# SSD stage of a two-layer hybrid trunk: every fourth head's weights multiplied with the masked products by VectorE instead of GpSimd

## The chip, the cores and the metric

The kernel runs on one core of a Trainium2 chip. The metric is the device time of one execution in microseconds. The engines are TensorE (PE, with its weight loads PEld), VectorE (DVE), ScalarE (ACT), GpSimd (POOL) and SyncE (SP), which here issues the DMAs.

## The reference, cut to what matters

Two layers over 256 latent and 256 context tokens of width 1024. Layer 0 mixes with an mLSTM and a bidirectional Mamba-2 SSD, layer 1 with RWKV-7; each ends with a mixture of 16 experts. The change is in the SSD scan of layer 0, whose core per chunk, head and direction is:

```
acum = cumsum(dt * a)                                   # per head
seg  = exp(where(causal, acum[:, None] - acum[None, :], -inf))
mmat = einsum('bcjgn,bcsgn->bcjsg', cc, bc)[..., None] * seg
y    = einsum('bcjsgr,bcsgrp->bcjgrp', mmat, x)         # inside a chunk
y    = y + einsum(cc, h_prev) * exp(acum)               # carried from the chunk before
h    = exp(a_end) * h + s_loc                           # the state
```

## The kernel before, in words

The program is a row of stages with a barrier between them: start, projection, mLSTM, SSD (`stage_ssd`), output projection (`stage_out`), mixture of experts, then layer 1. The output projection's weights but for the first slab, and all expert weights of layer 0, are issued by SyncE only in their own stages.

`stage_ssd` works on chunks of 128 tokens, four of them (`NT`), and on 32 units (`UNITS`): unit u is direction u // 16 and head u % 16. Each unit holds its four 128x128 blocks of weights as one tile `e[:, u % 4]` of 128x512; there are four such buffers (`EXPS`), and four PSUM banks for the products. Every engine has its own list of instructions in program order; semaphores tie them together:

- ScalarE, for each unit: four Relu instructions (L1096), the differences of the cumulated decays, which wait until TensorE has read the buffer four units before (`s_in`), then one exponential over 128x512 (L1104, `s_ex`). The Relus of unit u + 1 stand ahead of the exponential of unit u.
- GpSimd, for each unit: the product of `e` with the masked products `gm` (L1134, `s_w`), 128x512 by 128x512, both in SBUF. Between them stand, after given units, ten multiplications of 128x1024: inputs times dt (L1124, after units 1, 5, 9 and 11) and times the chunk's weights (L1147, after units 0, 3, 7, 12, 15 and 19).
- TensorE, for each unit: waits for the product (`s_w`), then four matmuls of `e` with the inputs (L1203, `s_in`; eight rows in the trace, since each f32 matmul is two). After given units come `local` (L1182, a chunk's own state) and `cross` (L1189, the carried part, which reads the state `hst`): `cross` after units 5, 7, 9, 11, 13 and 14, and again after 19, 21, 23, 25, 27 and 28.
- VectorE, for each unit: adds the product in PSUM to the output (L1015, `add_intra`, 128x256). After units 3, 4, 7, 9, 11 and 13 (and 17, 18, 21, 23, 25 and 27) it makes a state: a multiplication of two SBUF inputs (L1024) and an addition that reads PSUM (L1026), or a copy (L1031) for the first. After units 6, 8, 10, 12, 14 and 15 (and 20, 22, 24, 26, 28 and 29) it adds the carried part: a multiplication that reads PSUM (L1038) and an addition of two SBUF inputs (L1040).

TensorE may be up to four units ahead of VectorE's additions (`s_out`). After the last unit VectorE and ScalarE gate and norm the output, TensorE turns it, and the stage ends near 603 us.

Of the kernel before, what the change touches and what calls it, by code (L numbers as in the profile page):

```python
# [14 lines left out]
ALU = mybir.AluOpType  # L15
# [16 lines left out]
SS_HG = SS_H // SS_G  # L32
# [894 lines left out]
def stage_ssd(g, wo):  # L927
    nc, a = g.nc, g.a
    HW = SS_HG * SS_HD
    RING, EXPS = 8, 4  # L930
    ROW = lambda d, h: 32 * d + h
    ORDER = ((0, 1, 2, 3), (1, 0, 3, 2))
    UNITS = [(d, h) for d in range(2) for h in range(SS_H)]
# [7 lines left out]
    with ExitStack() as ctx:  # L941
# [5 lines left out]
        gm = sb("ss_gmask", [P, 2, SS_G, NT, P])  # L947
        e = sb("ss_exp", [P, EXPS, NT, P])
# [16 lines left out]
            "xp", "gated", "squares", "roots", "normed", "y_transposed", "y_out_v", "silu"))  # L965
        s_loc, s_int, s_h, s_ya = ([g.sem(f"ss_{n}{gr}") for gr in GROUPS] for n in ("local_state", "inter", "state", "inter_added"))
        s_bc = [g.sem(f"ss_acum_spread{i}") for i in range(RING)]
        s_rl = g.sem("ss_relu")
        hd = lambda x: x.rearrange("p (h k) -> p h k", h=SS_H)
        by_head = lambda x, c, d: x[:, c, 32 * d:32 * d + SS_H].rearrange("p (h o) -> p h o", o=1).broadcast_to([P, SS_H, SS_HD])  # L970
        XOUT = lambda k: xs[:, k // 2, 512 * (k % 2):512 * (k % 2) + 512] if k < 8 else bt[:, 2 * (k - 8):2 * (k - 8) + 2, :]
# [1 line left out]
        with nc.Block() as block:  # L973
# [13 lines left out]
            def _(dve):  # L987
# [21 lines left out]
                def add_intra(u):  # L1009
                    d, h = UNITS[u]  # L1010
                    dve.wait_ge(s_in, u + 1)
                    if u >= SS_H:
                        dve.wait_ge(s_out, u - SS_H + 1)
                    y = ys[:, :, h * SS_HD:(h + 1) * SS_HD]
                    dve.tensor_tensor(y, g.ps[u % EXPS][:, 0:NT * SS_HD].rearrange("p (c k) -> p c k", c=NT), y, ALU.add).then_inc(s_out, 1)  # L1015
# [4 lines left out]
                def state(d, k, gr):  # L1020
                    c = ORDER[d][k]
                    if k:
                        dve.wait_ge(s_int[gr], 3 * d + k)
                        dv.step(dve, dve.tensor_tensor(heads(hst[:, gr, :]), heads(hst[:, gr, :]), spread(eae, c, d, gr), ALU.mult))  # L1024
                        dve.wait_ge(s_loc[gr], 3 * d + k + 1)
                        dve.tensor_tensor(hst[:, gr, :], hst[:, gr, :], g.ps[4 + gr][:, :], ALU.add).then_inc(s_h[gr], 1)  # L1026
                    else:
                        if d:
                            dve.wait_ge(s_int[gr], 3)
                        dve.wait_ge(s_loc[gr], 3 * d + k + 1)  # L1030
                        dve.tensor_copy(hst[:, gr, :], g.ps[4 + gr][:, :]).then_inc(s_h[gr], 1)  # L1031
                    dve.wait_ge(s_h[gr], 3 * d + k + 1)
# [10 lines left out]
                dve.wait_ge(s_einc, 2)  # L1043
                dve.wait_ge(s_yd, SS_H)
                for u in range(len(UNITS)):
                    add_intra(u)
                    if u in STATE:
                        state(*STATE[u])
                    if u in CADD:
                        cross(u, *CADD[u])  # L1050
# [70 lines left out]
            @block.gpsimd  # L1121
            def _(pool):
                def xdt(d, t):
                    pool.tensor_tensor(hd(xd[:, d, t, :]), hd(xs[:, t, :]), by_head(dtcol, t, d), ALU.mult).then_inc(s_xd1, 1)  # L1124

                pool.wait_ge(s_colc, 2)
                pool.wait_ge(s_tpv, 3)
                pool.wait_ge(s_tpa, 7)
                xdt(0, 2)
                xdt(0, 3)  # L1130
                pool.wait_ge(s_gm, 4)
                for u, (d, h) in enumerate(UNITS):
                    pool.wait_ge(s_ex, u + 1)
                    pool.tensor_tensor(e[:, u % EXPS, :, :], e[:, u % EXPS, :, :], gm[:, d, h // SS_HG, :, :], ALU.mult).then_inc(s_w, 1)  # L1134
                    if u in XD:
                        xdt(1, XD[u])
                    if u in XP:
                        dd, k = XP[u]
                        c = ORDER[dd][k]
                        if (dd, k) == (0, 0):  # L1140
                            pool.wait_ge(s_colc, 3)
                            pool.wait_ge(s_xd0, 2)
                            pool.wait_ge(s_tp, 10)
                        if (dd, k) == (1, 0):
                            pool.wait_ge(s_xd1, 2 + NT)
                            pool.wait_ge(s_yd, SS_H)
                        pool.tensor_tensor(hd(XPS[dd][:, c, :]), hd(xd[:, dd, c, :]), by_head(wcol, c, dd), ALU.mult).then_inc(s_xp, 1)  # L1147

            @block.tensor
            def _(pe):  # L1150
                for gr in range(SS_G):
                    for c in range(NT):
                        mm = pe.matmul(g.ps[gr][:, c * P:(c + 1) * P], g.xc[:, 8 + gr, c * P:(c + 1) * P], g.xc[:, 10 + gr, c * P:(c + 1) * P], start=True, stop=True)
                    mm.then_inc(s_g, 1)
                for k in range(10):
                    if k >= 6:
                        pe.wait_ge(s_tpa, k - 5)
                    for i in range(4):
                        if k < 8:
                            src = g.xc[:, 4 * (k % 2) + i, (k // 2) * P:(k // 2 + 1) * P]  # L1160
                        else:
                            c = 2 * (k - 8) + i // 2
                            src = g.xc[:, 8 + i % 2, c * P:(c + 1) * P]
                        mm = pe.transpose(g.ps[2 + k % 6][:, i * P:(i + 1) * P], src, g.ident[:, :])
                    mm.then_inc(s_tp, 1)
                pe.wait_ge(s_rows, 32)
                pe.wait_ge(s_bd, 1)
                pe.wait_ge(s_gm, 4)
                pe.wait_ge(s_tpv, 1)
                pe.wait_ge(s_tpa, 5)  # L1170
                cols = lambda bank, src: [pe.transpose(g.ps[bank][:, 48 * c:48 * c + 48], src[:, c * P:(c + 1) * P], g.ident[0:48, 0:48]) for c in range(NT)][-1]
                cols(0, nac).then_inc(s_col, 1)
                cols(1, g.dt).then_inc(s_col, 1)
                pe.matmul(g.ps[6][:, 0:192], g.ones[0:48, :], bd[:, :, :].rearrange("p c r -> p (c r)"), start=True, stop=True).then_inc(s_ae, 1)
                cols(7, wend).then_inc(s_col, 1)

                def local(d, k, gr):
                    c = ORDER[d][k]
                    pe.wait_ge(s_xp, 3 * d + k + 1)
                    if 3 * d + k:  # L1180
                        pe.wait_ge(s_h[gr], 3 * d + k)
                    pe.matmul(g.ps[4 + gr][:, :], bt[:, c, gr * SS_N:(gr + 1) * SS_N], XPS[d][:, c, gr * HW:(gr + 1) * HW], start=True, stop=True).then_inc(s_loc[gr], 1)  # L1182

                def cross(d, k, gr):
                    c = ORDER[d][k]
                    pe.wait_ge(s_h[gr], 3 * d + k)
                    if 3 * d + k >= 2:
                        pe.wait_ge(s_ya[gr], 3 * d + k - 1)
                    pe.matmul(g.ps[6 + gr][:, :], g.xc[:, 10 + gr, c * P:(c + 1) * P], hst[:, gr, :], start=True, stop=True).then_inc(s_int[gr], 1)  # L1189

                pe.wait_ge(s_tpv, 3)
                pe.wait_ge(s_tpa, 7)
                pe.wait_ge(s_colc, 2)
                pe.wait_ge(s_ae, 1)
                for u, (d, h) in enumerate(UNITS):
                    pe.wait_ge(s_w, u + 1)
                    if h == 0:
                        pe.wait_ge(s_xd0, 2)
                        pe.wait_ge(s_xd1, 2 + 4 * d)
                    if u >= EXPS:  # L1200
                        pe.wait_ge(s_out, u - EXPS + 1)
                    for c in range(NT):
                        mm = pe.matmul(g.ps[u % EXPS][:, c * SS_HD:(c + 1) * SS_HD], e[:, u % EXPS, c, :], xd[:, d, c, h * SS_HD:(h + 1) * SS_HD], start=True, stop=True)  # L1203
                    mm.then_inc(s_in, 1)
                    if u in CROSS:
                        cross(*CROSS[u])
                    if u in LOCAL:
                        local(*LOCAL[u])
                pe.wait_ge(s_out, len(UNITS))
                for gr in GROUPS:  # L1210
                    pe.wait_ge(s_ya[gr], 6)
                for t in range(NT):
                    pe.wait_ge(s_n, 2 * (t + 1))
                    for c in range(DC):
                        mm = pe.transpose(g.ps[c][:, t * P:(t + 1) * P], ys[:, t, c * P:(c + 1) * P], g.ident[:, :])
                        if t == NT - 1:
                            mm.then_inc(s_t2, 1)
# [60 lines left out]
class ExpertWeights:  # L1278

    PER = 6  # L1280
    UNITS = PER * NE
# [1539 lines left out]
```

## Time and profile before

| | us |
|---|---|
| median of 3 runs | 2783.97 (2779.38 to 2784.66) |
| the profiled execution | 2779.9, its span 2777.8 |
| PE busy | 2348.6 (85%) |
| DVE busy | 795.6 (29%) |
| ACT busy | 527.6 (19%) |
| POOL busy | 316.6 (11%) |
| GpSimd's product L1134 | 32 instructions, from 512.11 to 581.42 us of the span |
| the 32 units, first exponential to last addition | 511.34 to 590.29 |

The shares are means over some 2800 us in which most stages are filled by matmuls or by the stream of weights. The edited work lies in 80 us of it, and is read from its own stretch.

### The profile page before, as it was taken

The numbers are of one execution on the slowest core, as the hardware profiler recorded it, in microseconds if no ns is written. First come the engines' busy times: TensorE is split into PE (matmuls) and PEld (weight loads), VectorE is DVE, ScalarE is ACT, GpSimd is POOL, SyncE is SP. The second block draws the span as 40 slices with busy tenths as digits, with TensorE's granted clock in tenths as the row PEclk, the third lists the DMA queues.
The fourth block names the chain that finished last, engine by engine and source line by source line (L and its number), as shares of the span: only waits on it lengthen the run. The fifth ranks groups of instructions, "written<-read, shape, count | busy, mean of one in ns | idle before, by whom it ended". The sixth has DMA issues, their size and how long they took to land. (4 is left out here: it accounts for less than half of the span.)

```text
span 2777.8 us, 41426 instructions
## 1 busy us (share of the span) xinstructions
PE 2348.6 (85%) x18063; PEld 1187.6 (43%) x18063; DVE 795.6 (29%) x1627; ACT 527.6 (19%) x1110; POOL 316.6 (11%) x480
## 2 busy tenths in 40 slices
PE   7999985679698888788859958999987988878887
PEld 3333444544443333333324437888873332222222
DVE  2005517551321111111152025777633111001101
ACT  2001214750200000000030024444421000000001
POOL 0000000620000000000041006353410000000000
PEclk9999998789799999999979978999988999999999
DMA  8656110330599999999931243323229999999997
GB/s 293 258 219 236 65 60 1 105 147 10 209 421 424 424 424 424 424 424 424 423 114 46 78 138 74 53 47 71 41 72 370 422 424 424 424 424 424 424 424 304
DMA packets 204804, 709.31 MB, mean 255 GB/s; under 512 B 90460, under 2 KB 125076, under 8 KB 148432
## 3 DMA queue, kind: packets, MB, share of 16 engines
q1 hardware_dynamic: 204096, 706.45, 65.0%
q8 instruction: 143, 2.34, 0.4%
q14 instruction: 37, 0.30, 0.0%
q10 hardware_dynamic: 528, 0.22, 0.0%
HBM read 689.49 MB, written 17.12 MB: 254 GB/s over the span
## 5 line engine op out<-in xcount | busy, mean ns | idle before, releaser
L1640 PE MATMUL bank<-moe_w,moe_xT 128*64 128x512 f32 (+3 forms) x2568 | 530.8, 564 | 137.9 <-DMA moe_w<-in_exp_w 137.9
L1640 PEld LDWEIGHTS bank<-moe_w,moe_xT 128*32 128x32 f32 (+1 forms) x2568 | 165.8, 123 | 500.9 <-issue 340.6
L1667 PE MATMUL bank<-moe_w,moe_hidT 128*32 128x512 f32 (+1 forms) x1166 | 272.7, 600 | 12.0 <-ACT moe_hidT L1708 9.2
L1738 DVE TENSOR_TENSOR moe_silu<-bank,moe_silu 64x512 f32<-64x512 f32 (+3 forms) x96 | 61.9, 644 | 694.3 <-ACT moe_silu L1701 694.3
L1701 ACT ACTIVATE moe_silu<-bank 64x512 f32<-64x512 f32 (+3 forms) x96 | 53.0, 553 | 984.7 <-PE bank L1640 984.7
L1751 DVE COPY moe_rows<-bank 32x512 f32<-32x512 f32 x96 | 65.8, 686 | 374.6 <-PE bank L1667 373.8
L1781 POOL TENSOR_TENSOR moe_xn<-moe_xn,moe_w 128x1024 f32<-128x1024 f32 x6 | 18.1, 3011 | 1340.9 <-ACT moe_w L1717 1340.9
L504 PE MATMUL bank<-w_slab,mixT 128*128 128x512 f32 x384 | 167.9, 595 | 1.2 <-PE bank L504 1.2
L1667 PEld LDWEIGHTS bank<-moe_w,moe_hidT 128*32 128x32 f32 (+1 forms) x1166 | 89.0, 123 | 171.0 <-issue 160.4
L1901 PE MATMUL bank<-mixture,rw_slab 128*128 128x512 f32 (+1 forms) x384 | 143.6, 527 | 4.5 <-PE bank L1901 3.7
L501 PE MATMUL bank<-mixT,w_slab 128*128 128x512 f32 x320 | 143.6, 603 | 2.5 <-DVE mixT L571 2.5
L1640 PE MATMUL bank<-x_res,moe_xT 128*64 128x512 f32 (+3 forms) x504 | 103.5, 559 | 24.1 <-DMA x_res<-in_exp_w 24.1
L504 PEld LDWEIGHTS bank<-w_slab,mixT 128*128 128x128 f32 x384 | 72.0, 190 | 97.2 <-issue 93.9
L1364 PE MATMUL bank<-wo_slab,mixT 128*128 128x512 f32 x240 | 103.8, 593 | 1.8 <-DMA wo_slab<-in_ab_w_out 1.8
L1901 PEld LDWEIGHTS bank<-mixture,rw_slab 128*128 128x128 f32 x384 | 71.0, 190 | 77.2 <-issue 63.9
L501 PEld LDWEIGHTS bank<-mixT,w_slab 128*128 128x128 f32 x320 | 60.0, 192 | 85.2 <-issue 80.8
L1640 PEld LDWEIGHTS bank<-x_res,moe_xT 128*64 128x64 f32 (+1 forms) x504 | 33.3, 125 | 93.3 <-issue 66.6
L1364 PEld LDWEIGHTS bank<-wo_slab,mixT 128*128 128x128 f32 x240 | 45.5, 190 | 59.5 <-issue 56.4
L1667 PE MATMUL bank<-x_res,moe_hidT 128*64 128x512 f32 (+1 forms) x242 | 60.3, 610 | 3.9 <-ACT moe_hidT L1708 2.3
L1606 PEld LDWEIGHTS bank<-moe_pick,moe_xn 128*128 128x128 f32 x384 | 48.4, 203 | 25.5 <-issue 25.5
L1606 PE MATMUL bank<-moe_pick,moe_xn 128*128 128x128 f32 x384 | 54.1, 295 | 5.3 <-PEq L1434 5.3
L1203 PE MATMUL bank<-ss_xdt,ss_exp 128*128 128x64 f32 x256 | 39.4, 310 | 20.6 <-POOL ss_exp L1134 20.6
(491 smaller groups left out, 3066.2 us busy)
## 6 DMA issues: line engine op xcount, KB each, us to landing
moe_w<-in_exp_w SPq DMA_DIRECT2D x320, 1408.0 KB, 28.5
x_res<-in_exp_w SPq DMA_DIRECT2D x64, 1408.0 KB, 35.3
o_gate<-in_ada_w SPq DMA_DIRECT2D x27, 1024.0 KB, 6.4
w_slab<-in_ab_w_in SPq DMA_DIRECT2D x22, 1024.0 KB, 9.4
z_gate<-in_ada_w SPq DMA_DIRECT2D x13, 1024.0 KB, 6.5
mixT<-ss_rows SPq DMA_DIRECT2D x32, 256.0 KB, 3.3
x_inv_and_t<-x_blocks SPq DMA_DIRECT2D x32, 256.0 KB, 4.8
wo_slab<-in_ab_w_out SPq DMA_DIRECT2D x15, 512.0 KB, 9.8
```

Of the source, the lines that this page charges most:

```text
L501: mm = pe.matmul(ps[:, :], slab[:, n % RING, dc, m * P:(m + 1) * P], g.hT[:, dc, :], start=(dc == 0), stop=(dc == DC - 1))
L504: mm = pe.matmul(ps[:, :], g.hT[:, dc, m * P:(m + 1) * P], slab[:, n % RING, dc, :], start=(dc == 0), stop=(dc == DC - 1))
L1203: mm = pe.matmul(g.ps[u % EXPS][:, c * SS_HD:(c + 1) * SS_HD], e[:, u % EXPS, c, :], xd[:, d, c, h * SS_HD:(h + 1) * SS_HD], start=True, s ...
L1364: mm = pe.matmul(g.ps[2 * n + h][:, :], src[:, k, t * P:(t + 1) * P], wo.slabs[k][:, 512 * h:512 * h + 512], start=(k == 0), stop=(k == kc ...
L1606: mm = pe.matmul(g.ps[7 if i else FIRST_BANK[q]][:, (k * ns + n) * P:(k * ns + n + 1) * P], xn[:, 2 * n + j, c * P:(c + 1) * P], sel[:, n, ...
L1640: mm = pe.matmul(g.ps[k][64 * m:64 * m + M, 0:hi - lo], xg[:, i % 2, j, c, :], w[:, (2 * m + r) * FF + lo:(2 * m + r) * FF + hi], start=(c ...
L1667: mm = pe.matmul(g.ps[5 + m][64 * m:64 * m + M, :], hidt[:, c, :], w[:, at:at + 512], start=(c == 0), stop=(c == FC - 1))
L1701: act.activation(hid[:, lo:hi], g.ps[k][0:M, 0:hi - lo], ACT.Silu).then_inc(s_s, 1)
L1738: ins = dve.tensor_tensor(hid[:, lo:hi], g.ps[k][64:64 + M, 0:hi - lo], hid[:, lo:hi], ALU.mult)
L1751: ins = dve.tensor_copy(oe[32 * j:32 * j + 32, n, i, 512 * m:512 * m + 512], g.ps[5 + m][64 * m + 32 * n:64 * m + 32 * n + 32, :])
L1781: pool.tensor_tensor(acc[:, n, :], acc[:, n, :], gain[:, 1 if t < 2 else 0, :], ALU.mult).then_inc(s_tg, 1)
L1901: mm = pe.matmul(g.ps[k % 8][0:rows, 0:T - lo], lhs, mix[:, n % 2, c, lo:T], start=(c == 0), stop=(c == DC - 1))
```

## The change

`BY_VECTOR` are the units 3, 7, 11, ... 31. Their products leave GpSimd's loop (the 128x1024 multiplications after them stay where they are) and stand in VectorE's loop, two units ahead of the addition of the same unit: at the head of step u VectorE multiplies for unit u + 2, after a wait for that unit's exponential. TensorE waits for the new semaphore `s_wv` at those units, and for a lower count of `s_w` at the others.

```diff
-        s_rl = g.sem("ss_relu")
+        s_rl, s_wv = g.sem("ss_relu"), g.sem("ss_weights_vector")
+        BY_VECTOR = [u for u in range(len(UNITS)) if u % 4 == 3]
+        weighed = lambda eng, u: eng.wait_ge(s_wv, BY_VECTOR.index(u) + 1) if u in BY_VECTOR else eng.wait_ge(s_w, u + 1 - sum(v < u for v in BY_VECTOR))
...
                 for u in range(len(UNITS)):
+                    if u + 2 in BY_VECTOR:
+                        d, h = UNITS[u + 2]
+                        dve.wait_ge(s_gm, 4)
+                        dve.wait_ge(s_ex, u + 3)
+                        dve.tensor_tensor(e[:, (u + 2) % EXPS, :, :], e[:, (u + 2) % EXPS, :, :], gm[:, d, h // SS_HG, :, :], ALU.mult).then_inc(s_wv, 1)
                     add_intra(u)
...
                 for u, (d, h) in enumerate(UNITS):
-                    pool.wait_ge(s_ex, u + 1)
-                    pool.tensor_tensor(e[:, u % EXPS, :, :], e[:, u % EXPS, :, :], gm[:, d, h // SS_HG, :, :], ALU.mult).then_inc(s_w, 1)
+                    if u not in BY_VECTOR:
+                        pool.wait_ge(s_ex, u + 1)
+                        pool.tensor_tensor(e[:, u % EXPS, :, :], e[:, u % EXPS, :, :], gm[:, d, h // SS_HG, :, :], ALU.mult).then_inc(s_w, 1)
...
                 for u, (d, h) in enumerate(UNITS):
-                    pe.wait_ge(s_w, u + 1)
+                    weighed(pe, u)
```

VectorE's order from the first state to the addition of unit 7, before. `ss_y` with banks 0 to 3 are the additions of the units (bank u % 4), `ss_tmp` and the next row the carried part, `ss_state` the state; the numbers behind the names are those of the buffers:

```order
L1031 COPY ss_state_142<-bank5 128x512
L1015 TENSOR_TENSOR ss_y_129<-bank1,ss_y_129 128x4x64
L1015 TENSOR_TENSOR ss_y_129<-bank2,ss_y_129 128x4x64
L1038 TENSOR_TENSOR ss_tmp_143<-bank6,ss_einc_138 128x512
L1040 TENSOR_TENSOR ss_y_129<-ss_tmp_143,ss_y_129 128x512
L1015 TENSOR_TENSOR ss_y_129<-bank3,ss_y_129 128x4x64
```

And after (the same lines stand two to eight further down in the changed file):

```order
L1033 COPY ss_state_142<-bank5 128x512
L1052 TENSOR_TENSOR ss_exp_132<-ss_exp_132,ss_gmask_131 128x512
L1017 TENSOR_TENSOR ss_y_129<-bank1,ss_y_129 128x4x64
L1017 TENSOR_TENSOR ss_y_129<-bank2,ss_y_129 128x4x64
L1040 TENSOR_TENSOR ss_tmp_143<-bank6,ss_einc_138 128x512
L1042 TENSOR_TENSOR ss_y_129<-ss_tmp_143,ss_y_129 128x512
L1017 TENSOR_TENSOR ss_y_129<-bank3,ss_y_129 128x4x64
```

Unit 7's product (the row that writes `ss_exp`) stands ahead of the addition of unit 5 (bank 1).

GpSimd's order from the product of unit 6 to that of unit 13, before:

```order
L1134 TENSOR_TENSOR ss_exp<-ss_exp,ss_gmask 128x512 x2
L1147 TENSOR_TENSOR conv_out<-ss_xdt,ss_wcol 128x1024
L1134 TENSOR_TENSOR ss_exp<-ss_exp,ss_gmask 128x512 x2
L1124 TENSOR_TENSOR ss_xdt<-ss_x,ss_dtcol 128x1024
L1134 TENSOR_TENSOR ss_exp<-ss_exp,ss_gmask 128x512 x2
L1124 TENSOR_TENSOR ss_xdt<-ss_x,ss_dtcol 128x1024
L1134 TENSOR_TENSOR ss_exp<-ss_exp,ss_gmask 128x512
L1147 TENSOR_TENSOR ss_x<-ss_xdt,ss_wcol 128x1024
```

And after:

```order
L1142 TENSOR_TENSOR ss_exp<-ss_exp,ss_gmask 128x512
L1155 TENSOR_TENSOR conv_out<-ss_xdt,ss_wcol 128x1024
L1142 TENSOR_TENSOR ss_exp<-ss_exp,ss_gmask 128x512 x2
L1131 TENSOR_TENSOR ss_xdt<-ss_x,ss_dtcol 128x1024
L1142 TENSOR_TENSOR ss_exp<-ss_exp,ss_gmask 128x512
L1131 TENSOR_TENSOR ss_xdt<-ss_x,ss_dtcol 128x1024
L1142 TENSOR_TENSOR ss_exp<-ss_exp,ss_gmask 128x512
L1155 TENSOR_TENSOR ss_x<-ss_xdt,ss_wcol 128x1024
```

The products of units 7 and 11 are gone, and each 128x1024 multiplication behind them follows the product of the unit before at once.

## Rows read from the trace of the kernel before

**Rows 1.** Timeline of SyncE's queue, 600 to 740: start, us, what, count.
```profile
603.24 7.77 SPq L1329 DMA_DIRECT2D wo_slab<-in_ab_w_out  x15
...
722.96 4.50 SPq L1305 DMA_DIRECT2D moe_w<-in_exp_w  x8
```

**Rows 2.** Busy us (instructions) per engine by stretch; stretch, length, then PEclk, DMA share, GB/s.
```profile
core 0: us, PE busy (x) PEld busy (x) DVE busy (x) ACT busy (x) POOL busy (x), PEclk, DMA share, GB/s
512.00:529.00 17.00, 13.25 (x61) 10.56 (x62) 3.74 (x8) 13.03 (x38) 16.74 (x12) 0.65 0.38 121
529.00:548.00 19.00, 14.36 (x69) 8.85 (x69) 17.41 (x21) 13.21 (x38) 19.00 (x12) 0.91 0.37 115
548.00:563.00 15.00, 13.55 (x73) 9.82 (x73) 8.51 (x16) 12.10 (x35) 13.85 (x11) 0.89 0.38 117
563.00:583.00 20.00, 14.65 (x81) 10.41 (x81) 19.03 (x25) 18.68 (x43) 13.10 (x11) 0.98 0.12 39
```

**Rows 3.** Waits, 529 to 563: who waited for whom, us, times, longest.
```profile
PE bank L1203 <- POOL ss_exp L1134: 6.1, 6, 1.5
```

**Rows 4.** TensorE: unit 13, carried 13, 14, unit 20, carried 28; in brackets idle, releaser.
```profile
547.15 1.97 PE L1203 MATMUL bank<-ss_xdt,ss_exp 128*128 128x64 f32 x8 [0.55 <-POOL ss_exp L1134]
548.91 2.02 PE L1189 MATMUL bank<-ss_state,conv_out 128*128 128x512 f32 x2
...
551.87 1.08 PE L1189 MATMUL bank<-ss_state,conv_out 128*128 128x512 f32 x2
...
561.85 1.10 PE L1203 MATMUL bank<-ss_xdt,ss_exp 128*128 128x64 f32 x8 [1.06 <-POOL ss_exp L1134]
...
582.74 2.08 PE L1189 MATMUL bank<-ss_state,conv_out 128*128 128x512 f32 x2 [3.44 <-DVE ss_state L1026]
```

**Rows 5.** Timeline of VectorE, 563 to 590: states 21 and 27, addition 29, last carried sum.
```profile
565.32 1.43 DVE L1024 TENSOR_TENSOR ss_state<-ss_state,ss_eae 128x512 f32<-128x512 f32 x1
...
580.66 1.30 DVE L1024 TENSOR_TENSOR ss_state<-ss_state,ss_eae 128x512 f32<-128x512 f32 x1
...
586.51 0.42 DVE L1015 TENSOR_TENSOR ss_y<-bank,ss_y 128x256 f32<-128x256 f32 x1 [1.84 <-PE bank L1203]
...
587.77 0.69 DVE L1040 TENSOR_TENSOR ss_y<-ss_tmp,ss_y 128x512 f32<-128x512 f32 x1
```

**Rows 6.** Timeline of VectorE, units 5 to 11.
```profile
527.51 0.42 DVE L1015 TENSOR_TENSOR ss_y<-bank,ss_y 128x256 f32<-128x256 f32 x1
529.37 0.42 DVE L1015 TENSOR_TENSOR ss_y<-bank,ss_y 128x256 f32<-128x256 f32 x1 [1.43 <-PE bank L1203]
...
530.62 1.38 DVE L1040 TENSOR_TENSOR ss_y<-ss_tmp,ss_y 128x512 f32<-128x512 f32 x1
...
542.81 1.30 DVE L1024 TENSOR_TENSOR ss_state<-ss_state,ss_eae 128x512 f32<-128x512 f32 x1
544.15 0.69 DVE L1026 TENSOR_TENSOR ss_state<-ss_state,bank 128x512 f32<-128x512 f32 x1
```

**Rows 7.** Timeline of GpSimd, single instructions: units 6, 7, 8, then 23, 31.
```profile
526.89 1.28 POOL L1134 TENSOR_TENSOR ss_exp<-ss_exp,ss_gmask 128x512 f32<-128x512 f32 x1
528.32 1.27 POOL L1134 TENSOR_TENSOR ss_exp<-ss_exp,ss_gmask 128x512 f32<-128x512 f32 x1 [0.15 <-ACT ss_exp L1104]
529.55 1.91 POOL L1147 TENSOR_TENSOR conv_out<-ss_xdt,ss_wcol 128x1024 f32<-128x1024 f32 x1
531.41 1.72 POOL L1134 TENSOR_TENSOR ss_exp<-ss_exp,ss_gmask 128x512 f32<-128x512 f32 x1
...
564.93 1.27 POOL L1134 TENSOR_TENSOR ss_exp<-ss_exp,ss_gmask 128x512 f32<-128x512 f32 x1 [0.67 <-ACT ss_exp L1104]
...
579.70 1.72 POOL L1134 TENSOR_TENSOR ss_exp<-ss_exp,ss_gmask 128x512 f32<-128x512 f32 x1
```

**Rows 8.** Timeline of ScalarE: unit 7's exponential.
```profile
527.63 0.61 ACT L1104 ACTIVATE ss_exp<-ss_exp 128x512 f32<-128x512 f32 x1
```

**Rows 9.** Busy us by stretch, as rows 2: the stretch at the low clock.
```profile
546.00:551.00 5.00, 4.45 (x13) 2.81 (x13) 3.35 (x5) 2.46 (x7) 5.00 (x4) 0.50 0.15 56
```

## The prediction

> **What bounds the kernel now.** The profiled execution took 2779.9 us, 2777.8 of it the span. I read four things. First, what follows the edited stage. The SyncE queue issues the fifteen remaining slabs of the output weights only at 603.24, behind the stage's barrier, and the expert weights only at 722.96, behind the output projection [rows 1]. Nothing of the long stream of weights runs beside the edited stage, so a microsecond won or lost before 590 moves the whole rest: the exchange is one for one.
>
> Second, the table of stretches inside the stage [rows 2]. From 529 to 548 GpSimd is busy 19.00 of 19 us and VectorE 17.41. From 563 to 583 VectorE is busy 19.03 of 20, ScalarE 18.68 and GpSimd only 13.10. Only from 512 to 529 (VectorE 3.74 of 17) and from 548 to 563 (8.51 of 15) does VectorE have room. So "GpSimd is full, VectorE has 29% busy time" is true of the page and false of the place.
>
> Third, who waits: from 529 to 563 TensorE waited for GpSimd's products 6.1 us in six waits [rows 3]. That is the gain on offer there. Near the end it is VectorE that is waited for: the last carried product starts at 582.74 after 3.44 us of waiting for a VectorE state [rows 4].
>
> Fourth, single instructions of the two engines that trade work. A VectorE multiplication or addition of 128x512 whose inputs both lie in SBUF takes 0.69 us when GpSimd is silent, at 587.77 [rows 5]. Beside GpSimd it takes 1.38 at 530.62, 1.30 at 542.81 [rows 6], 1.43 at 565.32 and 1.30 at 580.66 [rows 5]. GpSimd's product takes 1.28 at 526.89, 1.27 at 528.32, and 1.72 where VectorE got in just ahead, at 531.41 and 579.70 [rows 7]. At 530.62 VectorE ends at 532.00, which is GpSimd's end of 529.55 + 1.91 = 531.46 plus about 0.5. The two do not share: one waits until the other's instruction ends. Of VectorE's 0.69, GpSimd pays 1.72 - 1.27 = 0.45. VectorE pays whatever is left of GpSimd's instruction, up to 1.9 us. VectorE's additions that read PSUM stay at 0.42 throughout [rows 6].
>
> **The change part by part.** It takes eight products off GpSimd (units 3, 7, ... 31), each 1.23 us from start to start (528.32 to 529.55), and puts eight on VectorE, each ahead of the addition of the unit two before. The product is of the form that waits for the port, so each costs VectorE 0.61 (0.69 less the usual overlap) to 0.69 + 1.9 = 2.6 us, and GpSimd 0.45 where it meets it. The new wait, VectorE for the unit's exponential, has the additions, states and carried parts of two units queued behind it.
>
> Units 0 to 6: TensorE is at the low granted clock here (0.65 over the stretch [rows 2]) and ScalarE waits for it. VectorE has room. Unit 3's product pushes GpSimd's unit 2 by 0.45, later absorbed by ScalarE. I take 0, with 0.4 as the end.
>
> Units 7 to 13 are the core. Unit 7's exponential ends at 527.63 + 0.61 = 528.24 [rows 8]. GpSimd's product of unit 6 ends at 528.17. With unit 7's product (528.32) gone, the 1.91 us multiplication behind it starts there and holds the port until about 530.05 [rows 7]. So VectorE, which stood ready at 527.85 after addition 5 began at 527.51 [rows 6], does unit 7's product at 530.05 to 530.7, and addition 5 only after it: 3.1 late. Of this the 1.43 of idle before addition 6 [rows 6] takes back half, 1.6 late. From here I lay both queues end to end, with the durations above and the port given in turn. VectorE's waits are now for whole GpSimd instructions: carried sum of unit 6 ends 533.6 (before 532.00); state product of unit 7 ends 536.0 (533.68); carried sum of unit 8 ends 539.6 (537.2). Then unit 11's product has to wait until 540.6 for the port, ends 541.3, and the state product of unit 9 ends at 543.6 (538.9). The state of unit 11 is complete at 549.6, where it was 544.15 + 0.69 = 544.84 [rows 6]: 4.8 late. GpSimd meanwhile runs ahead: unit 13's product ends at 544.6 and TensorE no longer waits for it (547.15, 0.55 [rows 4]). But TensorE's carried product of unit 13 (548.91 [rows 4]) needs that state: it moves to 549.6. The next one, of unit 14, needs the state of unit 13, behind unit 15's product: it moves from 551.87 [rows 4] to 554.2. The stretch costs +2.4. Bounds: 0, if the port gives way sooner and the cover (TensorE's slow products of 1.97 and 2.02 us [rows 4], which hid the old lateness) holds; +4.8, if nothing of the lateness is taken back.
>
> Units 14 to 20: GpSimd again paces TensorE. At 561.85 TensorE waits 1.06 [rows 4] for unit 20, whose product stands behind unit 19's product and a 1.9 us multiplication. Unit 19's product is gone, the one ahead of it too (unit 15), and the 1.06 goes. What is late next is VectorE, which has 6.5 us of room in this stretch [rows 2]: -1.1.
>
> Units 21 to 31: VectorE sets the pace. Units 23 and 27 add 0.61 to 1.35 each, 1.2 to 2.7. Taken back: the 0.74 that the state product at 565.32 waited for GpSimd's unit 23 (564.93 [rows 7]), and the 0.61 that the one at 580.66 waited for unit 31 (579.70). Unit 31's own product falls into VectorE's 1.84 us of idle before addition 29 at 586.51 [rows 5], cover enough for 0.69; without it, it would cost that. Sum -0.15 to +1.35: I take +0.6, nearer to the clean 0.69, since GpSimd is only two thirds busy here.
>
> Sum: 0 + 2.4 - 1.1 + 0.6 = +1.9 us.
>
> The granted clock adds noise of its own. TensorE stood idle about 3.4 us before 582.74 and went on at the low clock: there the carried product took 2.08, where 551.87 shows 1.08 [rows 4]. The low clock from 546 to 551 (0.50 [rows 9]) began after waits of at most 1.5 us [rows 3]. After the change such a wait (here of some 4 us, ahead of unit 13's carried product) lies elsewhere, and one more or less slow stretch of three or four groups of products is 3 us either way.
>
> On moving work between these two engines, the Trainium skill ("Perfetto Trace Analysis", Optimizing Scalar/DVE Operations) has a rule that speaks against this change: since they share an SBUF read port, offloading between them might not help. The rows bear the sharing out, 1.72 against 1.27. By the rule the sum would be 0 gain. By the port's own account in the rows it would be a gain: each moved product holds it 0.45 and not 1.23, 8 x 0.78 = 6.2 us less. My +1.9 lies beyond both, because the queue that gets the work is the full one.
>
> **The rivals.** (1) GpSimd's relief reaches the end. For it: TensorE's 6.1 us of waiting for GpSimd [rows 3]. Against: VectorE's 17.41 of 19. It would give -6.1 and -0.6 at the end, about 2773. (2) Slower: VectorE's queue becomes the path from unit 7 to the end and never gets its lateness back. The place is 548 to 563; it decides if VectorE shows under 1 us of idle there, where it had 6.5. Then 4.8 stays, units 15, 19, 23 and 27 add about 1.3 each, the two waits taken back give 1.35: 4.8 + 5.2 - 1.35 = +8.7, 2788.6 on the profiled base. For it: three of its four stretches were full of port waits; against: the room itself. (3) The moved product does not wait for the port, always 0.69, because its operands are plain rows of 512. Then units 7 to 13 cost under 1 and the whole is -1 to -3. Against: the state product at 542.81 is of the same two-input kind. (4) The change does not do what it says: unit 7's product would have to come late anyway, behind VectorE's other work, so that TensorE waits for VectorE in GpSimd's stead at each fourth unit, 8 x 0.5 at most, +4; that is inside the range.
>
> **How the numbers follow.** My forecast (+1.9, -1 to +5 with the clock) 0.72; rival 3 0.10; rival 4 0.05; rival 2 0.09; rival 1 0.04. The profiled execution gives 2779.9 + 1.9 = 2781.8. It lies 4.1 under the median of the three runs, which fall in a low and a high place (2779.38 and 2784.66). The median of new runs can lie in either: 2781.8 to 2785.9, of which I take 2784.5. The range has to hold both places and the slow stretch of the clock, 2779.4 - 1 to 2784.7 + 6: 2778.5 to 2790.5, with the rest of rivals 1 and 2 outside. A measurement of this kernel can tell about 0.2% (5.6 us) from no change. Faster by more needs rival 1 in full: 0.04. Slower by more is rival 2 and a little of the forecast's upper end: 0.10. Same 0.86.
>
> **What would show it.** Right: GpSimd's busy time falls by about 10 us less a few extensions to 1.72, VectorE's rises by 8 to 12. Of the eight new products most last over 1.2 us, and the one of unit 7 starts near 530. Addition 5 starts near 530.7 where it was 527.51. TensorE waits for a VectorE state ahead of unit 13's or 14's carried product, and no longer for unit 20. VectorE still has idle time between 550 and 565. The last addition ends within 3 us of 592. Wrong: new products of 0.69 throughout (rival 3), no idle on VectorE after 550 (rival 2), or a TensorE that never waits for a VectorE state before unit 21 (rival 1).

## The result, and the profile after

| | before | after |
|---|---|---|
| median of 20 runs each, us | 2782.30 | 2787.06 |
| lowest to highest | 2778.46 to 2788.24 | 2781.25 to 2794.77 |
| ratio, 95% interval | | 1.0014 [1.0008, 1.0020] |
| span of the profiled execution | 2777.8 | 2783.1 |
| last addition of a unit ends, us of the span | 590.29 | 594.33 |
| TensorE begins the output projection | 603.29 | 607.27 |

The change costs 3.9 us [2.2, 5.6] by the ratio of the record; the two medians lie 4.8 apart. The forecast was +1.9 and, at 0.86, no change beyond 0.2%; the sign and the place were right, the size half of what came. Of the 5.3 us between the two spans, 4.0 are won or lost before 607.27, which is the edited stage. The other 1.3 lie behind it, where the two programs are the same.

The stretches answer to [rows 2]; columns as there.

```profile
512.00:529.00 17.00, 13.05 (x61) 10.38 (x62) 4.97 (x9) 12.78 (x38) 16.09 (x11) 0.65 0.40 116
529.00:548.00 19.00, 13.62 (x64) 9.14 (x64) 18.34 (x20) 11.75 (x34) 18.86 (x11) 0.91 0.34 110
548.00:563.00 15.00, 11.41 (x58) 8.20 (x56) 11.42 (x17) 10.00 (x30) 6.15 (x5) 0.89 0.23 81
563.00:583.00 20.00, 17.30 (x88) 12.29 (x88) 17.05 (x26) 16.29 (x47) 10.13 (x9) 0.91 0.22 73
```

From 529 to 548 VectorE went from 17.41 to 18.34 of 19 us, and did less in them (20 instructions where it did 21). From 548 to 563 the relieved engine is idle: GpSimd 6.15 of 15 us where it had 13.85. TensorE did 58 matmul rows there, not 73.

VectorE's timeline of units 5 to 13, and the product of unit 19, answers to [rows 6] (start, us, engine, line, what; L1052 is the new product, L1017 an addition, L1026 and L1028 a state, L1042 a carried sum):

```profile
528.45 2.12 DVE L1052 TENSOR_TENSOR ss_exp<-ss_exp,ss_gmask 128x512 f32<-128x512 f32 x1 [0.90 <-ACT ss_exp L1111]
530.49 0.74 DVE L1017 TENSOR_TENSOR ss_y<-bank,ss_y 128x256 f32<-128x256 f32 x2
...
533.97 1.93 DVE L1026 TENSOR_TENSOR ss_state<-ss_state,ss_eae 128x512 f32<-128x512 f32 x1
...
539.48 1.65 DVE L1052 TENSOR_TENSOR ss_exp<-ss_exp,ss_gmask 128x512 f32<-128x512 f32 x1
541.05 0.41 DVE L1017 TENSOR_TENSOR ss_y<-bank,ss_y 128x256 f32<-128x256 f32 x1
541.38 2.05 DVE L1026 TENSOR_TENSOR ss_state<-ss_state,ss_eae 128x512 f32<-128x512 f32 x1
...
548.68 0.69 DVE L1028 TENSOR_TENSOR ss_state<-ss_state,bank 128x512 f32<-128x512 f32 x1
...
561.82 1.96 DVE L1052 TENSOR_TENSOR ss_exp<-ss_exp,ss_gmask 128x512 f32<-128x512 f32 x1 [1.17 <-ACT ss_exp L1111]
```

An instruction worth 0.69 us takes 2.12, 1.93, 1.65 and 2.05 here. GpSimd's side shows why: the 1.90 us multiplication started at 528.11 and ends at 530.01, and only then does unit 7's product run, to 530.57.

```profile
528.11 1.90 POOL L1155 TENSOR_TENSOR conv_out<-ss_xdt,ss_wcol 128x1024 f32<-128x1024 f32 x1
...
540.53 2.35 POOL L1155 TENSOR_TENSOR ss_x<-ss_xdt,ss_wcol 128x1024 f32<-128x1024 f32 x1
...
551.56 1.64 POOL L1142 TENSOR_TENSOR ss_exp<-ss_exp,ss_gmask 128x512 f32<-128x512 f32 x1 [3.46 <-ACT ss_exp L1111]
...
560.11 1.27 POOL L1142 TENSOR_TENSOR ss_exp<-ss_exp,ss_gmask 128x512 f32<-128x512 f32 x1 [5.23 <-ACT ss_exp L1111]
```

The last two rows are the other half of the story: GpSimd waits 3.46 and 5.23 us for exponentials. ScalarE in turn waits for TensorE, and TensorE for a VectorE state (ScalarE's row first, then TensorE's, which answer to [rows 4]):

```profile
558.23 1.28 ACT L1103 ACTIVATE ss_exp<-mixT,ss_accol 128x128 f32<-128x128 f32 x4 [4.95 <-PE bank L1211]
```

```profile
544.21 1.93 PE L1197 MATMUL bank<-ss_state,conv_out 128*128 128x512 f32 x2 [1.92 <-DVE ss_state L1028]
...
549.42 1.13 PE L1197 MATMUL bank<-ss_state,conv_out 128*128 128x512 f32 x2
...
554.53 2.01 PE L1197 MATMUL bank<-ss_state,conv_out 128*128 128x512 f32 x2 [3.14 <-DVE ss_state L1028]
556.33 2.71 PE L1211 MATMUL bank<-ss_xdt,ss_exp 128*128 128x64 f32 x16
...
563.84 1.10 PE L1211 MATMUL bank<-ss_xdt,ss_exp 128*128 128x64 f32 x8 [1.29 <-DVE ss_exp L1052]
564.78 2.00 PE L1197 MATMUL bank<-ss_state,conv_out 128*128 128x512 f32 x2
566.57 1.80 PE L1211 MATMUL bank<-ss_xdt,ss_exp 128*128 128x64 f32 x8
```

These are the carried products of units 11, 13 and 14, units 15 and 16, unit 19, the carried product of unit 19, and unit 20. The chain reads: TensorE stands 3.14 us at the carried product of unit 14. Unit 15's matmuls are queued behind it and do not release their buffer. So ScalarE cannot begin the Relus of unit 19 and GpSimd has nothing to multiply. TensorE goes on at the low clock (2.01 and 2.00, against 1.08 in [rows 4]). Unit 20 starts at 566.57, where it was 561.85. From 529 to 563 TensorE waited 6.1 us for GpSimd's products before ([rows 3]); after the change it waits there 6.5 us for VectorE's states and 2.0 for VectorE's products.

### The profile page after: what moved, and what is told of

Its sections match the earlier page's. It is cut to its first block and busy times, and to the rows that moved or that the text cites. A ratio compares the mean times of both kernels' runs of the same rounds, so it can differ in the third digit from the quotient of the medians.

```text
span 2783.1 us, 41431 instructions
## 1 busy us (share of the span) xinstructions
PE 2346.4 (84%) x18063; PEld 1186.6 (43%) x18063; DVE 808.8 (29%) x1635; ACT 527.6 (19%) x1110; POOL 309.2 (11%) x472
## 5 line engine op out<-in xcount | busy, mean ns | idle before, releaser
L1211 PE MATMUL bank<-ss_xdt,ss_exp 128*128 128x64 f32 x256 | 40.0, 314 | 18.8 <-POOL ss_exp L1142 14.9
```

## The experiments

All times are differences against the kernel before, from the ratio with its 95% interval, times 2783 us. "Port excess" is worked out for each profile from the groups of VectorE's instructions with two SBUF inputs in the stage (the carried sums, the state products and the new products, 505 to 597 us): their busy time less 0.69 us for each. "Stage" is read from the one profiled execution of each kernel: from its first exponential to the start of the output projection, 91.95 us in the kernel before (511.34 to 603.29), as a difference. A stretch of the stage that is the same program in two of these profiles took the same time within 0.4 us, up to the point where the edits differ (from the first exponential to the carried product of unit 14: before 40.53, e1 40.59, e10 40.54; the change 43.36, e2 43.37; e4 40.11, e9 39.75). e1 to e4 ran on one chip and e5 to e11 on another, each beside the kernel before.

| kernel | difference, us | stage, us | port excess, us |
|---|---|---|---|
| before | 0 | 0 | 10.0 over 20 |
| the change | +3.9 [2.2, 5.6] | +4.2 | 13.7 over 28 |
| e1: direction 1 only | -0.6 [-3.6, 2.2] | -1.2 | 9.8 over 24 |
| e2: direction 0 only | +4.7 [1.4, 7.8] | +4.4 | 13.9 over 24 |
| e3: second operand in PSUM | -1.4 [-4.2, 1.1] | 0.0 | 8.4 over 20 |
| e4: one unit ahead | -4.7 [-7.0, -2.2] | -3.4 | 8.7 over 28 |
| e5: units 11 and 15 only | +3.3 [1.1, 5.8] | +3.2 | 11.8 over 22 |
| e6: before, six buffers | -0.8 [-4.7, 2.8] | -4.0 | 10.3 over 20 |
| e7: the change, six buffers | +1.4 [-1.1, 3.6] | +2.7 | 14.7 over 28 |
| e8: one ahead, six buffers | +2.8 [0.3, 5.3] | +3.6 | 13.4 over 28 |
| e9: one ahead, direction 0 | -0.8 [-3.6, 1.7] | -0.9 | 11.8 over 24 |
| e10: one ahead, direction 1 | -3.6 [-6.1, -1.1] | -3.3 | 8.1 over 24 |
| e11: one ahead, PSUM | -2.8 [-5.3, -0.3] | -3.9 | 7.5 over 20 |

Every stage difference lies within the interval of its kernel, so what is won or lost in the stage reaches the end one for one, as far as these intervals can tell.

### e1 and e2: which units cost

```diff
-        BY_VECTOR = [u for u in range(len(UNITS)) if u % 4 == 3]
+        BY_VECTOR = [u for u in range(SS_H, len(UNITS)) if u % 4 == 3]
```

and for e2

```diff
-        BY_VECTOR = [u for u in range(len(UNITS)) if u % 4 == 3]
+        BY_VECTOR = [u for u in range(SS_H) if u % 4 == 3]
```

> Only units 19, 23, 27 and 31 go to VectorE. Theory A (VectorE's new products wait for the shared port and hold up the states and additions behind them, which costs where GpSimd is never silent, that is units 7 to 15): GpSimd is silent a third of the time here, so the cost is -1 to +1.5 us against the kernel before, and the stage's last addition ends within 1.5 us of 590.3. Theory B (each product costs the same wherever it stands): half of the change's +3.9, about +2 us.

> Only units 3, 7, 11 and 15 go to VectorE. Theory A: nearly the whole cost stays, +2.5 to +5 us against the kernel before; the state of unit 11 complete near 549.4, as after the change. Theory B: about +2 us.

Measured: e1 -0.6, e2 +4.7. Four products where GpSimd is full cost all of it, and four where it has pauses cost nothing that can be told. Each interval alone still holds the +2 of an equal price for every product; the 5.3 us between two kernels that move as many products is what speaks against it, and so do the profiles (-1.2 and +4.4). In e2's profile the output projection starts at 607.03, as after the change, and the state of unit 11 is complete at 548.87. One sign of e1 was missed: its last addition ends at 588.18, 2.1 us before 590.3 and not within 1.5.

### e3: the same place and size, without the port

```diff
-                        dve.tensor_tensor(e[:, (u + 2) % EXPS, :, :], e[:, (u + 2) % EXPS, :, :], gm[:, d, h // SS_HG, :, :], ALU.mult).then_inc(s_wv, 1)
+                        dve.tensor_tensor(e[:, (u + 2) % EXPS, :, :], e[:, (u + 2) % EXPS, :, :], g.ps[3][:, 256:384].rearrange("p (o j) -> p o j", o=1).broadcast_to([P, NT, P]), ALU.mult).then_inc(s_wv, 1)
```

> As after the change, but VectorE's second operand is a block in PSUM, so the eight products have one SBUF input (the masked products are left out for these units; the work's size and place are the same). Theory A, the port: each product takes 0.69 us, GpSimd is not held up by them, and the kernel is 1.5 to 3 us faster than before. Rival C (the place in the queue and the wait for ScalarE's exponential do the harm, not the port): still +2 to +4 us.

Measured: -1.4. The kernel is 5.3 us faster than the change by the ratios and 4.1 by the profiles, though the products stand in the same place and VectorE still waits 3.5 us in three waits for exponentials. The gain of 1.5 to 3 us over the kernel before is not shown: the interval reaches to +1.1, and the stage of the profile is as long as before. The eight products last 686 to 689 ns:

```profile
L1052 DVE TENSOR_TENSOR ss_exp<-ss_exp,bank x8: 686/686/689, 518.5 to 585.5; 128x512 f32<-128x512 f32 x8
...
  ACT ss_exp L1111: 3.5, 3
```

After the change the same row reads:

```profile
L1052 DVE TENSOR_TENSOR ss_exp<-ss_exp,ss_gmask x8: 691/941/2118, 517.5 to 589.7; 128x512 f32<-128x512 f32 x8
...
  ACT ss_exp L1111: 3.5, 3
```

So the wait for ScalarE, the same 3.5 us in both, is not what costs. The waiting for the port is (on both engines: GpSimd's 35 instructions of the stage also fell, from 57.2 to 55.9 us). (The interval of the change begins at +2.2, above e3's +1.1.) The profile says where: e3 begins the carried product of unit 14 39.26 us after the first exponential, the change 43.36, the kernel before 40.53. Behind that point e3 loses what the change loses, which the runs with six buffers take up below. Not all of the port excess is in the new products (9.7 us busy for eight, 4.2 too many): the state products, which nobody edited, went from 9.7 to 11.4 us. The carried sums went the other way, from 14.1 to 11.9.

```profile
L1026 DVE TENSOR_TENSOR ss_state<-ss_state,ss_eae 128x512 f32<-128x512 f32 x8 | 11.4, 1422 | 0.0
L1052 DVE TENSOR_TENSOR ss_exp<-ss_exp,ss_gmask 128x512 f32<-128x512 f32 x8 | 9.7, 1210 | 3.7 <-ACT ss_exp L1111 3.5
```

### e4, e9, e10 and e11: one unit ahead

```diff
-                    if u + 2 in BY_VECTOR:
-                        d, h = UNITS[u + 2]
+                    if u + 1 in BY_VECTOR:
+                        d, h = UNITS[u + 1]
                         dve.wait_ge(s_gm, 4)
-                        dve.wait_ge(s_ex, u + 3)
+                        dve.wait_ge(s_ex, u + 2)
```

and in the product's operands `(u + 1) % EXPS` for `(u + 2) % EXPS`. e9 and e10 restrict `BY_VECTOR` as e2 and e1 do, e11 takes e3's operand.

> As after the change, but each product stands one unit ahead of its addition instead of two, so behind the state or carried part of the step before. Rival C (harm from standing ahead of work that is ready): back to the time before, -1 to +1 us, with no VectorE wait for an exponential. Theory A with the port alone: +2.5 us or more.

Measured: -4.7 [-7.0, -2.2], which neither account had. Both gave this version no gain, and it is faster than both kernels. Its products still use the port (691 to 1903 ns, 3.5 us too many for the eight), yet the whole port excess fell to 8.7 us over 28 instructions, from 13.7 for the same 28. The busy time of all three groups fell: 11.1, 9.0 and 7.9 us, against 11.9, 9.7 and 11.4. To find where the gain is, the two directions were run apart.

> One unit ahead, only units 3, 7, 11 and 15. If the gain of the version one unit ahead comes from the stretch where GpSimd was full, nearly all of its 4.7 us is here: -3 to -5 us against the kernel before. If it is the sum of both directions, about -2.

> One unit ahead, only units 19, 23, 27 and 31. GpSimd is not the bound here: -1 to +1 us by the first reading, about -2 if both directions share the gain.

> All eight products one unit ahead, with the second operand in PSUM (the masked products are left out for these units). If the port still costs there, this is 1 to 3 us faster than the version one unit ahead, -5.5 to -8 us against the kernel before; if it no longer does, the same -4 to -5.5.

Measured: e9 -0.8, e10 -3.6, e11 -2.8. I had placed the gain in direction 0, where GpSimd was full. The times alone do not say where it is, since the intervals of e9 and e10 overlap; the profiles put it in direction 1 (stage -0.9 in e9, -3.3 in e10, -3.4 in e4). e10's profile shows it. VectorE from 565 to 583:

```profile
565.01 0.68 DVE L1026 TENSOR_TENSOR ss_state<-ss_state,ss_eae 128x512 f32<-128x512 f32 x1
...
566.45 1.68 DVE L1052 TENSOR_TENSOR ss_exp<-ss_exp,ss_gmask 128x512 f32<-128x512 f32 x1
...
569.29 0.69 DVE L1042 TENSOR_TENSOR ss_y<-ss_tmp,ss_y 128x512 f32<-128x512 f32 x1
...
573.05 0.69 DVE L1042 TENSOR_TENSOR ss_y<-ss_tmp,ss_y 128x512 f32<-128x512 f32 x1
...
578.82 0.68 DVE L1026 TENSOR_TENSOR ss_state<-ss_state,ss_eae 128x512 f32<-128x512 f32 x1
```

In [rows 5] the same kinds take 1.43 and 1.30: here all eight state products and carried sums of this stretch last 0.68 or 0.69. GpSimd makes room for them:

```profile
566.32 1.26 POOL L1142 TENSOR_TENSOR ss_exp<-ss_exp,ss_gmask 128x512 f32<-128x512 f32 x1 [2.23 <-ACT ss_exp L1111]
568.07 1.27 POOL L1142 TENSOR_TENSOR ss_exp<-ss_exp,ss_gmask 128x512 f32<-128x512 f32 x1 [0.48 <-ACT ss_exp L1111]
571.26 1.28 POOL L1142 TENSOR_TENSOR ss_exp<-ss_exp,ss_gmask 128x512 f32<-128x512 f32 x1 [1.93 <-ACT ss_exp L1111]
```

Every fourth product is gone from GpSimd and leaves a pause of about 2 us. After the change it leaves such pauses too (2.23 and 1.77 us before the products at 579.12 and 582.16), so the pauses alone are not what sets this order apart. What is gained at the end can be read on TensorE, which met the last state after 3.44 us of waiting before ([rows 4], 582.74), and now after 0.78 at 580.28 and at the full clock:

```profile
580.28 1.12 PE L1197 MATMUL bank<-ss_state,conv_out 128*128 128x512 f32 x2 [0.78 <-DVE ss_state L1028]
581.24 1.89 PE L1211 MATMUL bank<-ss_xdt,ss_exp 128*128 128x64 f32 x16
```

e11 takes the port away from the new products of this version and is no faster (-2.8 against -4.7, intervals overlapping; stage -3.9 against -3.4). What I expected of e11 if the port still cost, 1 to 3 us, did not come. That their port waits are off the path is not shown by this: in its profile e11 is 2.8 us ahead of e4 at the carried product of unit 19 and loses 2.1 of it up to that of unit 28, at a lower granted clock (0.91 against 1.00 from 563 to 583). That the two engines' instructions fall into each other's pauses when the product stands one unit ahead is what these rows show. Why just this order falls so, and whether it would after another edit, was not isolated.

### e5: does it have to begin with unit 7?

```diff
+        BY_VECTOR = [11, 15]
```

> Only units 11 and 15 go to VectorE, two units ahead; unit 7 and its wait for the exponential stay out. If the port waits of the full stretch are enough (theory A), +1.5 to +4 us against the kernel before. If the lateness had to begin with unit 7 (my step of 3.1 us at the addition of unit 5), under +1 us.

Measured: +3.3. Unit 7's wait for the exponential is not needed. Two products in the full stretch cost as much as eight, within the intervals (stage +3.2 against +4.2). Both last 1.64 us, and the state product behind the first has 2.05 us as after the change:

```profile
537.57 1.64 DVE L1052 TENSOR_TENSOR ss_exp<-ss_exp,ss_gmask 128x512 f32<-128x512 f32 x1
539.13 0.41 DVE L1017 TENSOR_TENSOR ss_y<-bank,ss_y 128x256 f32<-128x256 f32 x1
539.47 2.05 DVE L1026 TENSOR_TENSOR ss_state<-ss_state,ss_eae 128x512 f32<-128x512 f32 x1
```

### e6, e7 and e8: the ring of four buffers

```diff
-    RING, EXPS = 8, 4
+    RING, EXPS, BUFS = 8, 4, 6
...
-                    if u >= EXPS:
-                        act.wait_ge(s_in, u - EXPS + 1)
+                    if u >= BUFS:
+                        act.wait_ge(s_in, u - BUFS + 1)
```

with six tiles in `e`, indexed by `u % BUFS`; the PSUM banks stay at `u % EXPS`.

> The kernel before with six weight buffers in place of four; the PSUM banks stay four. Control for the next run. ScalarE waits less for TensorE: 0 to -4 us.

> The changed kernel with six weight buffers. Theory D (what was not given back behind unit 13 is the ring: TensorE waits for a state with the next unit's matmuls behind it, ScalarE then finds no free buffer and GpSimd nothing to multiply): the change costs under 2 us here, against the kernel before with six buffers. If VectorE's queue alone is what costs, the difference to that control stays +3 us or more.

> Products one unit ahead (the version that was 0.17% faster) and six buffers. If the two gains add, -5 to -8 us against the kernel before; if VectorE's queue is then the bound, no better than either alone, -2 to -5 us.

Measured: e6 -0.8, e7 +1.4, e8 +2.8. Between e7 and its control e6 lie 2.2 us, with intervals that hold both under 2 and over 3, so the times do not decide about theory D. The profiles speak against it: with six buffers the change costs 6.6 us of the stage (94.61 against 88.00), with four 4.2. ScalarE's waits for TensorE did fall, to 14.9 us from 20.0 after the change, and the port excess rose to 14.7. With six buffers the version one unit ahead loses all its gain, 7.5 us, and its port excess goes from 8.7 back to 13.4 us. My reading is that a deeper ring lets GpSimd run on with fewer pauses and that VectorE pays for it at the port. That is argued and not isolated: GpSimd's waits for exponentials fell only from 20.8 to 18.3 us, and without moved products six buffers left the port excess at 10.3 us, where it was 10.0.

What the six buffers do settle is the stretch behind the carried product of unit 14, in which the change loses more than half of its 4.2 us. The table gives, for each profile, TensorE's wait ahead of that product, and the time from its start to the start of the carried product of unit 19:

| kernel | wait, us | carried 14 to carried 19, us |
|---|---|---|
| before | 0 | 7.84 |
| the change | 3.14 | 10.25 |
| e2 | 3.14 | 9.49 |
| e3 | 3.25 | 10.38 |
| e5 | 3.25 | 11.12 |
| e6: before, six buffers | 0 | 7.43 |
| e7: the change, six buffers | 2.81 | 10.38 |

In the six kernels that are not listed the wait is at most 1.22 us and the stretch takes 7.65 to 9.06. In e7 TensorE does not pause once between the two:

```profile
554.57 1.13 PE L1197 MATMUL bank<-ss_state,conv_out 128*128 128x512 f32 x2 [2.81 <-DVE ss_state L1028]
555.53 3.41 PE L1211 MATMUL bank<-ss_xdt,ss_exp 128*128 128x64 f32 x16
...
564.95 1.08 PE L1197 MATMUL bank<-ss_state,conv_out 128*128 128x512 f32 x2
```

From 556 to 562 it is busy 6.00 of 6 us at half the clock (0.50):

```profile
556.00:562.00 6.00, 6.00 (x24) 4.97 (x23) 4.00 (x6) 3.50 (x10) 2.35 (x2) 0.50 0.20 61
```

So there the 2.95 us over e6 are the low clock: TensorE waited for nothing. e3 is the same in this stretch: no pause behind the wait of 3.25, granted clock 0.50 from 554 to 558, 10.38 us, and no port wait in its new products. The low clock followed the long wait in four of these five kernels; in e5 it was there already (0.50 from 549).

## Why the prediction was right, and where it was off

The measured median lies in the forecast range, but that says little: the range is 12 us wide and holds no change as well as the +8.7 of the slower rival (2788.6). The median of 2787.06 is 2.6 above the 2784.5 that was taken. (The range's ends are given as 2778.5 and 2790.5, where its own terms give 2778.4 and 2790.7.) What can be tested are the steps.

**What bounds.** Right: VectorE had no room from 529 to 548, and what was won or lost before the output projection came through one for one (3.98 of the stage in 607.27 - 603.29, against 3.9 by the ratio). VectorE's busy time rose by 13.2 us to 808.8, a little more than the 8 to 12 named, and GpSimd's fell by 7.4 to 309.2.

**The price of a product.** Right as a range, 0.69 to 2.6 us: measured 0.69 to 2.12, with the one of unit 7 ending at 530.57 (laid out: 530.7) and addition 5 starting at 530.49 (530.7). "Most last over 1.2 us" was too much: 1.19, 2.12, 1.65, 0.69, 1.96 and three times 0.69, so three of eight.

**Units 7 to 13.** Right to a third of a microsecond. The state product of unit 7 ends at 535.90 (536.0), that of unit 9 at 543.43 (543.6), the state of unit 11 at 549.37 (549.6). TensorE's carried products of units 13 and 14 start at 549.42 and 554.53 (549.6 and 554.2). The term was +2.4 and is +2.7. e2 and e5 put the loss there, e3 puts it on the port. One place came out right for another reason: the carried product of unit 13 shows no wait for a state. TensorE had already waited 1.45 us ahead of the carried product of unit 9, 1.62 for the product of unit 11, and 1.92 for a state ahead of the carried product of unit 11 (544.21, before 541.09), and the sum has none of these.

**Units 14 to 20.** This step failed: the -1.1, given because "What is late next is VectorE, which has 6.5 us of room in this stretch". It measured +2.1 (2.66 late at the carried product of unit 14, 4.72 at unit 20). I gave back 1.1 us because unit 20 no longer stands behind unit 19's product. The wait on GpSimd did go, but unit 20 starts 4.7 late instead of 1.3. I looked for what is late next on VectorE and found room there, which it had (11.42 of 15 us). The lateness had already passed on: TensorE's 3.14 us wait holds unit 15, hence ScalarE's Relus of unit 19 (4.95), hence the exponential for which VectorE then waits 1.17 before unit 19's product. That product then waits for the port behind the 1.90 multiplication (1.96 in all), and TensorE waits 1.29 for it. TensorE also ran at the low clock from 554.8 to 557 and from 565 to 567 (0.50 in both):

```profile
554.80:557.00 2.20, 2.20 (x6) 1.17 (x6) 1.51 (x3) 0.00 (x0) 0.08 (x1) 0.50 0.10 35
565.00:567.00 2.00, 2.00 (x5) 0.96 (x5) 1.19 (x3) 1.84 (x6) 1.35 (x2) 0.50 0.44 152
```

The rows divide the +2.1. TensorE runs without a pause from 554.53 to 562.5, and the carried product of unit 14 with units 15 and 16, up to the next `local` row (558.88, before 554.55), takes 4.35 us at mostly the low clock and took 2.68 before: +1.7 from the clock. The wait for unit 19's product and what goes with it add 0.7, and the step to unit 20 gives back 0.35 (its wait of 1.06 is gone, but the carried product of unit 19 takes 2.00). I had named such slow stretches as noise of 3 us either way and left them out of the sum. Here they belonged in it: e3 and e7 lose the same 2.5 to 3 us in this stretch behind the same long wait, e7 without any pause of TensorE. What the sum lacked is the low clock behind TensorE's long wait (the wait itself I had named, ahead of unit 13's carried product; it came ahead of unit 14's) and the way of that wait through unit 15's buffer to unit 19.

**Units 21 to 31.** From 4.7 late to 4.0 late, -0.7 where I had +0.6. Up to the carried product of unit 28 nothing was given back: it starts 5.0 late (587.75, before 582.74). The rest is the clock: that product took 2.08 at the low clock before, behind a wait of 3.44, and takes 1.13 now, behind 2.41, so 0.95 of the gain is luck by this forecast.

```profile
587.75 1.13 PE L1197 MATMUL bank<-ss_state,conv_out 128*128 128x512 f32 x2 [2.41 <-DVE ss_state L1028]
```

On VectorE, unit 23's and 27's products took the clean 0.69, and the states and carried sums behind GpSimd's pauses became shorter (0.68 at 571.35, where [rows 5] has 1.43). e1 (-0.6, stage -1.2) agrees with about nothing for this half.

**The sum.** 2.7 + 2.0 - 0.7 = +4.0 by the profile, against 2.4 - 1.1 + 0.6 = +1.9.

**The rivals.** That GpSimd's relief reaches the end was wrong; it had been given 4 in 100. The rival that the product does not use the port was wrong as a forecast, but e3, which makes it true, gave -1.4, within its -1 to -3. The rival in which TensorE waits for VectorE's products in GpSimd's stead, at 5 in 100, came true in part: four such waits, 3.9 us, where 8 x 0.5 had been allowed; the waits for VectorE's states were 10.5 us. The slower one, all lateness kept to the end (+8.7), did not come: VectorE kept 3.6 us of idle from 548 to 563.

**The rule weighed.** The sentence of the Trainium skill ("Perfetto Trace Analysis", Optimizing Scalar/DVE Operations), that offloading between these two engines might not help, held for the order of this change. e4 shows that it can help: the same eight products, each one step later in VectorE's queue, made the kernel 0.17% faster.

## What to carry to other kernels

Before work goes from GpSimd to VectorE, read both in the stretch where it lands, and count each VectorE instruction with two SBUF inputs as 0.69 us plus what is left of GpSimd's current instruction; instructions that were not edited pay too. Follow a lateness through the next in-order queue (here TensorE's, then the buffers it frees), and not only on the engine that got the work. Where the change makes TensorE stand idle for some 3 us, put the slow stretch that follows into the sum: here it cost 1.7 to 3 us. Try the moved instruction at another place of the same queue before giving the idea up: one position made the difference between +3.9 and -4.7 us here.

## What the runs showed of the hardware

A VectorE instruction with two SBUF inputs and a GpSimd instruction did not run side by side: VectorE's 128x512 product of two SBUF tiles took 0.69 us alone and up to 2.12 us beside a 1.90 us GpSimd multiplication, ending 0.56 us after it. GpSimd paid less, 1.72 us for a product that takes 1.27. The same VectorE product with its second input in PSUM took 0.686 to 0.689 us eight times out of eight beside GpSimd's work (e3).

After a wait of TensorE of 2.81 to 3.25 us the granted clock fell to 0.50 in four profiles (the change, e2, e3, e7), and the way from there to the carried product of unit 19 took 1.7 to 3.0 us longer than in the kernel before (e7: than in e6). How long a wait has to be is not shown: the low clock from 546 to 551 in the kernel before ([rows 9]) followed waits of at most 1.5 us.

Not expected was that more buffers can cost: with six instead of four the version one unit ahead went from -4.7 to +2.8 us, its port excess from 8.7 to 13.4 us. Without moved products six buffers did neither (-0.8 us, 10.3 against 10.0).
